# Attention softmax of a two-layer encoder: masks added by the matrix engine, one maximum per head, scale moved into the exponential

## The chip, the cores and the metric

The kernel runs on the 8 cores of one Trainium2 chip. A core has a matrix engine (TensorE, PE in the profile, with its weight loads as PEld), a vector engine (VectorE, DVE), a scalar engine (ScalarE, ACT), a general engine (GpSimd, POOL) and a queue that issues the transfers (SyncE, SP). Each engine works through its own list of instructions in order, and semaphores tie the lists together. All cores run the same program on different data and exchange nothing. The time is the device time of the slowest core in microseconds (us).

## The reference

Two sequences of 256 tokens go through the same two-layer encoder. What matters here is the attention of one layer: 16 heads of 64 columns, 8 of them global (kind 0) and 8 with a window and a sink (kind 1).

```python
def global_axial_attention(q, k, v, q_gain, k_gain, ang2d):
    q = apply_rope(rms_norm(q, q_gain, QK_EPS), ang2d) * (HEAD_DIM ** -0.5)
    k = apply_rope(rms_norm(k, k_gain, QK_EPS), ang2d)
    ...
        s = jnp.einsum('bqkgd,bskd->bkgqs', qblk, k)
        p = jax.nn.softmax(s, axis=-1)
        return jnp.einsum('bkgqs,bskd->bqkgd', p, v)

def window_sink_attention(q, k, v, sink, ang1d):
    q = apply_rope(q, ang1d) * (HEAD_DIM ** -0.5)
    ...
        s = jnp.where(mask, s, -jnp.inf)          # |query - key| <= 128
        m = jnp.maximum(jnp.max(s, -1, keepdims=True), sink_l)
        e = jnp.exp(s - m)
        denom = jnp.sum(e, -1, keepdims=True) + jnp.exp(sink_l - m)
        return jnp.einsum('bkgqs,bskd->bqkgd', e / denom, vblk)
```

After it come an output projection, a layer norm, a gated convolution with two large products, a gate, and the next layer.

## The kernel before

Cores 0 to 3 take the first sequence, cores 4 to 7 the second. Every core computes the first layer (`l == 0` in the code) for all 256 tokens, as two tiles of 128 rows, and the second layer only for its own quarter (66 rows with a halo). The products of layer 0 are made of three fp32r products each, from weights split into a high and a low part (`w_hi` by ACT, `w_lo` by POOL or DVE). One list, `PLAN`, written out by `plan()` from `layer_0_steps()` and its like, fixes the order of steps; each engine walks it and takes the steps that are its own. Splits of weights for later products stand in the list between attention steps.

The attention of layer 0 is 16 groups, one per head; a group `g` has the two row tiles of one head (`parts(l, g)`), groups 0 to 7 are of kind 0 and 8 to 15 of kind 1. Its steps go through the engines like this:

- `scores`: PE makes a 128x512 bank of PSUM, 256 key columns for each row tile, from four matmuls (L1508 and L1509: the keys' high and low part against stacked queries).
- `max`: DVE, for each row tile, runs one custom instruction on 128x256 (L1181) that adds the mask (kind 1) or a zero (kind 0), multiplies by minus the scale, writes the result back into PSUM and keeps the smallest value in an accumulator, which a second, short instruction then reads out into `neg_max`. Kind 0's scale is the query's inverse norm `rq`, one number per row; kind 1's is a constant, and its accumulator starts from minus the sink.
- `exp`: ACT exponentiates both halves (L897) with `scale=-1.0`, `neg_max` as bias, and the row sums accumulated into `den`; kind 1 has a short exponential of the sink ahead (L892).
- `norm`: DVE adds the sink's part (L1191), takes the reciprocal (L1193), and POOL multiplies the 128x512 probabilities by it (L807).
- `probs_t`, `probs_copy`, `pv`: PE transposes (L1519), ACT or DVE copies to SBUF (L907, L1201), PE multiplies by the values (L1535).
- `heads_hi`, `heads_lo`: ACT squares and scales the head's output (L921, L922), DVE makes its low part (L1207), POOL adds squares (L796).

`attention_steps` orders them: in round `g` come scores `g + 1` or `g + 2`, then max `g`, norm `g - 1`, copies of `g - 3`, exp `g`, the heads of earlier groups, then transposes of `g - 2`. Fillers in it hold the rotation of the queries of kind 1 (`rotate`, L1026 to L1082, and the query splits L878 and L1163), the first products of the output projection (`outa`, on PE) and splits. The weights' transfers are issued by SP (L707) as their places come free.

Of the kernel before, what the change touches and what calls it, by code (L numbers as in the profile page):

```python
# [418 lines left out]
def encoder(nc, x_seq, p_seq, p_own, weights, vectors, rows, columns, rope, mask, select, place, y_own):  # L419
    with ExitStack() as ctx:  # L420
        def sb(name, shape, dt=F32):
            return ctx.enter_context(nc.sbuf_tensor(name, shape, dt))
# [58 lines left out]
        cols = sb("cols", [P, DEPTH, COLS])  # L481
        rope_sb = sb("rope_sb", [P, 4, 3, HD])
        rope_a = sb("rope_a", [P, 4, 3, HD])
        masks = sb("masks", [P, 3, SEQ])
        sel = sb("sel", [P, TT, R])
        place_sb = sb("place_sb", [P, R + 1])
        ident = sb("ident", [P, P])
        mean_of = sb("mean_of", [P, P])
        ones = sb("ones", [P, 1])
        zero = sb("zero", [P, 1])  # L490
# [30 lines left out]
        norm2_landed = [landing(f"norm2_landed{l}") for l in range(DEPTH)]  # L521
        y_stored = landing("y_stored")
        const_made = landing("const_made")

        w_hi_done = signal("w_hi_done", "split")
        lo_pool = signal("lo_pool", "split", only=lambda s: not lo_on_vector(s[2]))
# [291 lines left out]
        def _(act):  # L818
            for step in PLAN:
# [60 lines left out]
                elif kind == "exp":  # L880
# [3 lines left out]
                    if g >= 4:  # L884

                        act.wait_ge(*turned_full.after(("probs_t", l, g - 4)))
                    two = parts(l, g)
                    if two[0][0]:

                        for i, (_, h, t) in enumerate(two[:1] if l == 0 else two):  # L890
                            out, at = (sink_e[0:n, g % 2, :], slice(0, TT)) if l == 0 else (sink_e[0:n, g % 2, i:i + 1], slice(0, 1))
                            ins = act.activation(out, neg_max[0:n, 1, at, h], ACT.Exp,  # L892
                                                 bias=gains[0:n, l, 2 * HD + h:2 * HD + h + 1], scale=1.0)
                        ins.then_inc(sink_done.sem, 1)
                    for i, (k, h, t) in enumerate(two):
                        at = slice(i * 256, (i + 1) * 256)
                        ins = act.activation(probs[0:n, g % 4, at], ps[0:n, score_bank(l, g), at], ACT.Exp,  # L897
                                             bias=neg_max[0:n, k, t, h:h + 1], scale=-1.0, accum_out=den[0:n, k, t, h:h + 1])
                    ins.then_inc(exp_done.sem, 1)
                elif kind == "probs_copy" and step[2] % 2 == 0:  # L900
                    g = step[2]
# [6 lines left out]
                elif kind == "heads_hi":  # L908
# [10 lines left out]
                    elif l and b == 0:  # L919
# [2 lines left out]
                    act.activation(outputs(l)[0][:, j, :], ps[:, bank, 0:n], ACT.Identity, bias=zero[:, :],  # L922
                                   scale=o_gain(l, k, b)).then_inc(o_hi_done.sem, 1)
                elif kind == "p_split":
                    (bank,) = BANKS["p_t", l]
                    act.wait_ge(*turned_full.after(("p_t", l)))
                    src = ps[:, bank, :].rearrange("p (k n) -> p k n", k=KP)
# [50 lines left out]
        def _(dve):  # L978
# [135 lines left out]
            for step in PLAN:  # L1114
# [51 lines left out]
                elif kind == "max":  # L1166
                    g = step[2]
                    n = ROWS[l]
                    if g == 0:
# [2 lines left out]
                        dve.tensor_scalar(neg_rq[0:n, 0:TILES[l], :], rq[0:n, 0:TILES[l], :], -1.0, None, ALU.mult)  # L1172
                        dve.drain()
                    dve.wait_ge(*sc_full.after(("scores", l, g)))
                    for i, (k, h, t) in enumerate(parts(l, g)):
                        row = ps[0:n, score_bank(l, g), i * 256:(i + 1) * 256]
                        if k == 0:
                            added, scale, least = zero[0:n, 0:1].to_broadcast([n, SEQ]), neg_rq[0:n, t, h:h + 1], -MASKED
                        else:
                            added, scale, least = masks[0:n, t if l == 0 else 2, :], -HD ** -0.5, neg_sinks[0:n, h:h + 1]  # L1180
                        ins = dve.tensor_tensor_reduce(row, row, added, scale, least, ALU.add, ALU.min, neg_max[0:n, k, t, h:h + 1])  # L1181
# [150 lines left out]
        def _(pe):  # L1332
# [96 lines left out]
            for step in PLAN:  # L1429
# [65 lines left out]
                elif kind == "scores":  # L1495
# [9 lines left out]
                    for i, (k, h, t) in enumerate(parts(l, g)):  # L1505
                        out = ps[0:n, bank, i * 256:(i + 1) * 256]
                        q = queries(l)[:, k * HEADS + h, q_cols(l, t)]
                        pe.matmul(out, q, k_split[:, k, 0, h // 4, :], start=True, stop=False, skip_group_check=True)  # L1508
                        ins = pe.matmul(out, q, k_split[:, k, 1, h // 4, :], start=False, stop=True, skip_group_check=True)  # L1509
                    ins.then_inc(sc_full.sem, 1)  # L1510
                elif kind == "probs_t":
                    g = step[2]
# [315 lines left out]
```

## Time and profile before

| what | value |
|---|---|
| median of three runs | 524.59 us (522.19 to 538.89) |
| the profiled execution's own time | 527.63 us |
| span of its slowest core, core 2 | 524.9 us |
| spans of the eight cores | 514.7 to 524.9 us |
| mean granted TensorE clock, core 2 | 0.956 |
| busy on core 2: PE, DVE, ACT, POOL | 479.0, 243.5, 215.5, 240.2 us |

The profiled execution lies 2.7 us above its span: that is what stands around the first and the last instruction. A busy time adds up whole instructions from start to end, so two instructions of one engine that overlap in its pipeline count twice; start times tell what an instruction takes from the next one. Every row below is of core 2.

### The profile page before, as it was taken

The page shows a single profiled execution, that of the slowest core. Times are in us where ns is not written, and L with a number is a line of the kernel's source. Part 1 is how long each engine was busy: PE and PEld are TensorE (multiplying, and loading weights), DVE is VectorE, ACT ScalarE, POOL GpSimd, SP SyncE. Part 2 cuts the span into 40 slices and gives each one's busy share as a digit, 9 for nine tenths or more (in the row PEclk, how much of TensorE's full clock was granted, in tenths as well). Part 3 has the DMA queues.
Part 4 walks back from the last instruction along what each step waited for, and adds up shares of the span by engine and source line. Part 5 has one row for each costly group of instructions (what it writes and reads, how often), then busy time and mean ns, then how long its engine had stood idle before and what let it go on. Part 6 is the DMA issues. An engine that isn't in the chain of part 4 may idle for free.

```text
span 524.9 us, 8598 instructions; the slowest of 8 cores (514.7 to 524.9 us)
## 1 busy us (share of the span) xinstructions
PE 479.0 (91%) x3323; PEld 374.6 (71%) x3323; DVE 243.5 (46%) x525; ACT 215.5 (41%) x419; POOL 240.2 (46%) x146
## 2 busy tenths in 40 slices
PE   6599758899999999999999999989978999999983
PEld 6488645678789999999999888877364345447641
DVE  3874787756576453442345321385372331033203
ACT  1445378745446455555555433221274010223200
POOL 2748449638699868658673534441134000000000
PEclk9999898999999999999999999999966979999996
DMA  7978403124355966565465555879992769999970
GB/s 231 278 242 275 122 0 122 40 81 162 120 201 177 317 211 203 170 201 191 165 196 173 194 177 210 282 248 303 324 335 84 248 182 297 294 337 342 317 271 21
DMA packets 31365, 109.47 MB, mean 209 GB/s; under 512 B 3613, under 2 KB 4701, under 8 KB 31325
## 3 DMA queue, kind: packets, MB, share of 16 engines
q1 hardware_dynamic: 31325, 108.93, 64.7%
q8 instruction: 26, 0.43, 0.3%
q14 instruction: 14, 0.11, 0.1%
HBM read 108.65 MB, written 0.26 MB: 207 GB/s over the span
## 4 chain that ended last, share of the span: by engine, by line
PE 72%; DMA 10%; DVE 6%; ACT 5%; POOL 3%; issue 2%; DVEq 1%; SPq 0%; POOLq 0%; ACTq 0%
PE ps L1385 16%; PE ps L1386 16%; PE ps L1387 16%; DMA raw<-in_weights_dram 10%; PE ps L1420 6%; PE ps L1415 6%; PE ps L1653 5%; POOL w_lo L813 2%; ACT probs L897 2%; PE ps L1535 2%; PE ps L1519 1%; ACT w_hi L827 1%; PE ps L1648 1%; DVE ps L1181 1%; PE ps L1463 1%
## 5 line engine op out<-in xcount | busy, mean ns | idle before, releaser
L813 POOL TENSOR_TENSOR w_lo<-raw,w_hi 128x1024 fp32r<-128x1024 f32 x78 | 192.2, 2480 | 78.2 <-ACT w_hi L827 77.3
L827 ACT ACTIVATE w_hi<-raw 128x1024 fp32r<-128x1024 f32 x100 | 105.3, 1057 | 94.4 <-PE ps L1387 69.6
L1386 PE MATMUL ps<-xt_lo,w_hi 128*128 128x256 f32 x352 | 99.6, 283 | 0.0
L1387 PE MATMUL ps<-xt_hi,w_lo 128*128 128x256 f32 x352 | 99.6, 283 | 0.0
L1385 PE MATMUL ps<-xt_hi,w_hi 128*128 128x256 f32 x352 | 99.6, 283 | 0.0
L1385 PEld LDWEIGHTS ps<-xt_hi,w_hi 128*128 128x128 f32 x352 | 67.6, 192 | 0.0
L1386 PEld LDWEIGHTS ps<-xt_lo,w_hi 128*128 128x128 f32 x352 | 67.6, 192 | 0.0
L1387 PEld LDWEIGHTS ps<-xt_hi,w_lo 128*128 128x128 f32 x352 | 67.6, 192 | 0.0
L783 POOL TENSOR_TENSOR ln_r<-ln_r,half_neg 128x1 f32<-128x1 f32 (+1 forms) x8 | 4.4, 555 | 116.3 <-DVE ln_r L1103 97.7
L1119 DVE TENSOR_TENSOR w_lo<-raw,w_hi 128x1024 fp32r<-128x1024 f32 x22 | 33.2, 1508 | 52.6 <-ACT w_hi L827 52.5
L1385 PE MATMUL ps<-w_hi,xt_hi 128*128 128x512 f32 x96 | 39.5, 411 | 3.1 <-DVE xt_lo L1141 1.4
L807 POOL TENSOR_TENSOR probs<-probs,den 128x512 f32<-128x512 f32 (+1 forms) x24 | 24.9, 1043 | 32.6 <-DVE den L1193 32.6
L1281 DVE SCALAR_TENSOR_TENSOR h_new<-ps,cols,h_new 128x255 f32<-128x255 f32 x44 | 21.2, 482 | 39.9 <-ACT h_new L955 38.3
L1386 PE MATMUL ps<-w_lo,xt_hi 128*128 128x512 f32 x96 | 38.4, 400 | 0.0
L1387 PE MATMUL ps<-w_hi,xt_lo 128*128 128x512 f32 x96 | 38.3, 398 | 0.0
L1387 PE MATMUL ps<-w_hi,h_lo 128*128 128x512 f32 x88 | 34.9, 396 | 0.0
L1385 PE MATMUL ps<-w_hi,h_hi 128*128 128x512 f32 x88 | 34.9, 396 | 0.0
L1386 PE MATMUL ps<-w_lo,h_hi 128*128 128x512 f32 x88 | 34.9, 396 | 0.0
L970 ACT ACTIVATE h_new<-h_new 128x256 f32<-128x256 f32 (+1 forms) x28 | 11.6, 414 | 41.3 <-DVE h_new L1281 32.2
L897 ACT ACTIVATE probs<-ps,neg_max 128x256 f32<-128x256 f32 (+1 forms) x48 | 22.2, 474 | 9.9 <-DVE neg_max L1181 9.8
L1290 DVE SCALAR_TENSOR_TENSOR h_new<-ps,cols,h_new 128x64 f32<-128x64 f32 x44 | 9.5, 277 | 31.9 <-ACT h_new L963 31.4
L1385 PEld LDWEIGHTS ps<-w_hi,xt_hi 128*128 128x128 f32 x96 | 18.8, 195 | 7.6 <-DVE xt_lo L1141 1.6
(208 smaller groups left out, 829.6 us busy)
## 6 DMA issues: line engine op xcount, KB each, us to landing
raw<-in_weights_dram SPq DMA_DIRECT2D x118, 512.0 KB, 4.2
raw_w<-in_weights_dram SPq DMA_DIRECT2D x36, 512.0 KB, 19.1
raw_h<-in_weights_dram SPq DMA_DIRECT2D x15, 512.0 KB, 12.5
raw_xt<-in_weights_dram SPq DMA_DIRECT2D x12, 512.0 KB, 18.6
raw_x<-in_weights_dram SPq DMA_DIRECT2D x6, 512.0 KB, 17.2
raw_p<-in_weights_dram SPq DMA_DIRECT2D x5, 512.0 KB, 6.4
ln_g<-in_vectors_dram SPq DMA_DIRECT2D x4, 512.0 KB, 7.3
ln_b<-in_vectors_dram SPq DMA_DIRECT2D x4, 512.0 KB, 8.6
```

Of the source, the lines that this page charges most:

```text
L807: pool.tensor_tensor(blocks, blocks, den_of(l, g).unsqueeze(2).to_broadcast([ROWS[l], 2, SEQ]), ALU.mult).then_inc(p_norm.sem, 1)
L813: pool.tensor_tensor(w_lo[:, RING_AT[s], :], landing_place(s), w_hi[:, RING_AT[s], :].bitcast(F32), ALU.subtract).then_inc(lo_pool.sem, 1)
L827: act.activation(w_hi[:, RING_AT[s], :], landing_place(s), ACT.Copy).then_inc(w_hi_done.sem, 1)
L897: ins = act.activation(probs[0:n, g % 4, at], ps[0:n, score_bank(l, g), at], ACT.Exp, bias=neg_max[0:n, k, t, h:h + 1], scale=-1.0, accum_ ...
L1119: dve.tensor_tensor(w_lo[:, RING_AT[s], :], landing_place(s), w_hi[:, RING_AT[s], :].bitcast(F32), ALU.subtract).then_inc(lo_dve.sem, 1)
L1281: ins = dve.scalar_tensor_tensor(out=dst, in0=src, scalar=conv_w(l, 2 * a, j), in1=dst, op0=ALU.mult, op1=ALU.add)
L1385: pe.matmul(out, a[0], b[0], start=first, stop=False, skip_group_check=loose)
L1386: pe.matmul(out, a[0], b[1], start=False, stop=False, skip_group_check=loose)
L1387: return pe.matmul(out, a[1], b[0], start=False, stop=last, skip_group_check=loose)
L1415: ins = pe.matmul(ps[0:R, bank, :], left[:, first + i, :], w[:, i, :], start=starts and i == 0, stop=stops and i == 1)
L1420: return [pe.matmul(ps[n * OWN:(n + 1) * OWN, bank, at], left, pair[n], start=first, stop=last) for n in range(2)]
L1653: ins = pe.matmul(ps[32 * c:32 * c + 32, bank, 0:width], xot[:, k, at:at + 32], w[:, ki, c * width:(c + 1) * width], start=first, stop=last)
```

## The change

For layer 0 alone, the step `max` becomes two instructions per head: one plain maximum over both halves of the bank at once (`tensor_reduce` on 128x2x256 from PSUM into a 128x2 tile `largest`), a drain, and one short instruction on 128x2 that turns the two maxima into `neg_max`: `tensor_tensor` with `neg_rq` for kind 0, `tensor_scalar` with the constant scale and minus the sink for kind 1. Nothing is written back to PSUM, so the exponential takes the raw scores and its `scale` becomes the row's `rq` (a pointer to one number per row) for kind 0 and the constant 1/8 for kind 1. For kind 1 the mask is added by PE as a third matmul per row tile: an identity against the mask, both rounded to fp32r. ACT makes those two tiles once, in the step `p_split` ahead of the attention; the rounded mask lies in the place of the mask itself. Layer 1 keeps the old form.

```diff
+        with nc.sbuf_tensor("masks_r", [P, TT, SEQ], F32R) as masks_r:
+            pass
         masks = sb("masks", [P, 3, SEQ])
+        ident_r = sb("ident_r", [P, P], F32R)
+        largest = sb("largest", [P, 2 * HEADS, TT])
...
+                    scales = [(rq[:, t, h:h + 1] if k == 0 else HD ** -0.5) if l == 0 else -1.0 for k, h, t in two]
...
-                                             bias=neg_max[0:n, k, t, h:h + 1], scale=-1.0, accum_out=den[0:n, k, t, h:h + 1])
+                                             bias=neg_max[0:n, k, t, h:h + 1], scale=scales[i], accum_out=den[0:n, k, t, h:h + 1])
...
                 elif kind == "p_split":
+                    if l == 0:
+                        act.wait_ge(fixed_landed, 16 * (5 + DEPTH))
+                        act.activation(ident_r[:, :], ident[:, :], ACT.Copy)
+                        act.activation(masks_r[:, :, :], masks[:, 0:TT, :], ACT.Copy).then_inc(masks_rounded, 1)
...
                     dve.wait_ge(*sc_full.after(("scores", l, g)))
+                    if l == 0:
+                        k, h, _ = parts(l, g)[0]
+                        dve.tensor_reduce(largest[:, g, :], ps[:, score_bank(l, g), :].rearrange("p (q n) -> p q n", q=TT), AX_X, ALU.max)
+                        dve.drain()
+                        if k == 0:
+                            dve.tensor_tensor(neg_max[:, 0, :, h], largest[:, g, :], neg_rq[:, :, h], ALU.mult).then_inc(max_done.sem, 1)
+                        else:
+                            dve.tensor_scalar(neg_max[:, 1, :, h], largest[:, g, :], -HD ** -0.5, neg_sinks[:, h:h + 1], ALU.mult, ALU.min).then_inc(max_done.sem, 1)
+                        continue
...
-                        ins = pe.matmul(out, q, k_split[:, k, 1, h // 4, :], start=False, stop=True, skip_group_check=True)
+                        masked = l == 0 and k == 1
+                        ins = pe.matmul(out, q, k_split[:, k, 1, h // 4, :], start=False, stop=not masked, skip_group_check=True)
+                        if masked:
+                            pe.wait_ge(masks_rounded, 1)
+                            ins = pe.matmul(out, ident_r[:, :], masks_r[:, t, :], start=False, stop=True, skip_group_check=True)
```

On DVE, this is from the norm of group 8 to the norm of group 9, with the maximum of group 10 between them (ISA is the custom instruction and its read). Before:

```order
L1193 RECIPROCAL den<-den 128x2
L1181 ISA ps,neg_max<-ps,masks,neg_sinks 128x256 [waits sc_full]
L1181 ISA neg_max 128x1
L1181 ISA ps,neg_max<-ps,masks,neg_sinks 128x256
L1181 ISA neg_max 128x1
L1191 TENSOR_TENSOR den<-den,sink_e 128x2 [waits sink_done,exp_done]
L1193 RECIPROCAL den<-den 128x2
```

And in the changed kernel (the drain between the two new instructions is no row):

```order
L1212 RECIPROCAL den<-den 128x2
L1187 TENSOR_REDUCE largest<-ps 128x2 [waits sc_full]
L1192 TENSOR_SCALAR neg_max<-largest,neg_sinks 128x2
L1210 TENSOR_TENSOR den<-den,sink_e 128x2 [waits sink_done,exp_done]
L1212 RECIPROCAL den<-den 128x2
```

Four rows became two, in the same place; the other groups read alike. On PE, this is the last group of scores, group 15, between the row sums of squares of the first eight heads (`ones`) and the output projection (`w_hi`, `o_hi`). Before:

```order
L1544 MATMUL ps<-ones,o_squares 128x1 [waits squares_summed,pt_dve]
L1544 MATMUL ps<-ones,o_squares 128x1
L1508 MATMUL ps<-k_split,q_stack 128x256 [waits exp_done]
L1509 MATMUL ps<-k_split,q_stack 128x256
L1508 MATMUL ps<-k_split,q_stack 128x256
L1509 MATMUL ps<-k_split,q_stack 128x256
L1385 MATMUL ps<-w_hi,o_hi 128x512 [waits lo_pool,o_split,exp_done]
```

And in the changed kernel:

```order
L1567 MATMUL ps<-ones,o_squares 128x1 [waits squares_summed,pt_dve]
L1567 MATMUL ps<-ones,o_squares 128x1
L1527 MATMUL ps<-k_split,q_stack 128x256 [waits exp_done]
L1529 MATMUL ps<-k_split,q_stack 128x256
L1532 MATMUL ps<-masks_r,ident_r 128x256 [waits masks_rounded]
L1527 MATMUL ps<-k_split,q_stack 128x256
L1529 MATMUL ps<-k_split,q_stack 128x256
L1532 MATMUL ps<-masks_r,ident_r 128x256 [waits masks_rounded]
L1404 MATMUL ps<-w_hi,o_hi 128x512 [waits lo_pool,o_split,exp_done]
```

Two matmuls of 256 columns joined the four, and all that follows on PE stands behind them; groups 8 to 14 gained the same two. On ACT, this is from the step `p_split` (`pt_hi`) to the first exponential. Before:

```order
L867 ACTIVATE squares<-ps 128x512 [waits qk_ss,w_used]
L929 ACTIVATE pt_hi<-ps 128x512 [waits turned_full]
L878 ACTIVATE q_stack<-ps 64x4x128 [waits turned_full]
L878 ACTIVATE q_stack<-ps 64x4x128
L878 ACTIVATE q_stack<-ps 64x4x128 [waits turned_full]
L878 ACTIVATE q_stack<-ps 64x4x128
L897 ACTIVATE probs,den<-ps,neg_max 128x256 [waits max_done]
```

And in the changed kernel:

```order
L872 ACTIVATE squares<-ps 128x512 [waits qk_ss,w_used]
L933 ACTIVATE ident_r<-ident 128x128 [waits fixed_landed]
L934 ACTIVATE masks_r<-masks 128x512
L939 ACTIVATE pt_hi<-ps 128x512 [waits turned_full]
L883 ACTIVATE q_stack<-ps 64x4x128 [waits turned_full]
L883 ACTIVATE q_stack<-ps 64x4x128
L883 ACTIVATE q_stack<-ps 64x4x128 [waits turned_full]
L883 ACTIVATE q_stack<-ps 64x4x128
L903 ACTIVATE probs,den<-ps,neg_max,rq 128x256 [waits max_done]
```

The two roundings stand ahead of `p_split` and of the query splits, and the exponential of kind 0 reads one more operand, `rq`.

## Rows read from the trace of the kernel before

**Rows 1.** Stretches of core 2: us, busy time (instructions) of PE, PEld, DVE, ACT, POOL, clock, DMA.

```profile
61.00:72.00 11.00, 8.47 (x56) 6.92 (x54) 9.41 (x28) 5.54 (x19) 3.13 (x3) 1.00 0.00 0
...
80.00:97.00 17.00, 13.03 (x89) 9.16 (x88) 12.24 (x45) 13.95 (x46) 14.94 (x13) 0.91 0.37 119
97.00:116.00 19.00, 19.00 (x105) 14.23 (x106) 11.91 (x29) 11.10 (x26) 7.30 (x10) 1.00 0.17 56
116.00:345.00 229.00, 228.31 (x1500) 208.62 (x1499) 104.08 (x150) 113.26 (x157) 154.68 (x66) 1.00 0.60 197
```

**Rows 2.** The chain that ended last, 61 to 97 us: start, us, what.

```profile
62.39 1.03 ACT probs L897 x4
...
76.22 2.36 POOL w_lo L813
...
80.82 1.93 PE ps L1535 x8
```

**Rows 3.** Groups by line and shape, whole span: count, then busy us, mean ns.

```profile
L1181 DVE CUSTOM_DVE_ANT_0 ps<-ps,masks,neg_sinks 128x256 f32<-128x256 f32 x16 | 7.1, 484 | 0.0
...
L922 ACT ACTIVATE o_hi<-ps,zero,cols 128x256 fp32r<-128x256 f32 x8 | 4.6, 575 | 0.0
...
L921 ACT ACTIVATE o_squares<-ps 128x256 f32<-128x256 f32 x8 | 3.1, 389 | 3.5 <-PE ps L1535 3.5
```

**Rows 4.** Timeline of DVE: start, us, what; an earlier reduction, then the first maximum.

```profile
44.07 0.69 DVE L1054 TENSOR_REDUCE rq<-squares 128x8 f32<-128x512 f32 x1 [0.17 <-issue]
44.84 0.17 DVE L1057 TENSOR_SCALAR rq<-rq 128x8 f32<-128x8 f32 x1
...
61.40 0.49 DVE L1181 CUSTOM_DVE_ANT_0 ps<-ps,zero,neg_rq 128x256 f32<-128x256 f32 x1 [1.34 <-PE ps L1509]
61.81 0.14 DVE L1181 DVE_READ_ACCUMULATOR2_ANT neg_max<- 128x1 f32 x1
61.81 0.49 DVE L1181 CUSTOM_DVE_ANT_0 ps<-ps,zero,neg_rq 128x256 f32<-128x256 f32 x1
```

**Rows 5.** Timeline of ACT; in brackets idle time before it and what ended it.

```profile
57.23 1.20 ACT L878 ACTIVATE q_stack<-ps 64x512 fp32r<-64x512 f32 x2 [3.58 <-PE ps L1493]
...
82.77 0.39 ACT L921 ACTIVATE o_squares<-ps 128x256 f32<-128x256 f32 x1 [0.41 <-PE ps L1535]
...
83.50 0.29 ACT L892 ACTIVATE sink_e<-neg_max,gains 128x2 f32<-128x2 f32 x1
...
87.81 0.34 ACT L892 ACTIVATE sink_e<-neg_max,gains 128x2 f32<-128x2 f32 x1
```

**Rows 6.** Timeline of POOL.

```profile
34.10 8.10 POOL L813 TENSOR_TENSOR w_lo<-raw,w_hi 128x1024 fp32r<-128x1024 f32 x3
...
80.54 2.36 POOL L813 TENSOR_TENSOR w_lo<-raw,w_hi 128x1024 fp32r<-128x1024 f32 x1
...
85.75 2.37 POOL L813 TENSOR_TENSOR w_lo<-raw,w_hi 128x1024 fp32r<-128x1024 f32 x1
```

**Rows 7.** Timeline of DVE, three instructions that run while POOL works.

```profile
38.43 1.43 DVE L1057 TENSOR_SCALAR rk<-rk 128x2 f32<-128x2 f32 x1
...
85.97 0.48 DVE L1181 CUSTOM_DVE_ANT_0 ps<-ps,masks,neg_sinks 128x256 f32<-128x256 f32 x1
...
87.27 0.87 DVE L1191 TENSOR_TENSOR den<-den,sink_e 128x2 f32<-128x2 f32 x1 [0.35 <-ACT probs L897]
```

**Rows 8.** Timeline of PE: values' products, a wait, the scores of group 15.

```profile
80.75 1.98 PE L1535 MATMUL ps<-probs_t,v_buf 128*64 128x256 f32 x8
...
84.87 1.08 PE L1535 MATMUL ps<-probs_t,v_buf 128*64 128x256 f32 x8
...
89.27 0.63 PE L1519 MATMUL ps<-ident,probs 128*128 128x128 f32 x4 [1.72 <-POOL probs L807]
...
97.05 0.28 PE L1509 MATMUL ps<-k_split,q_stack 128*128 128x256 f32 x1
97.17 0.28 PE L1508 MATMUL ps<-k_split,q_stack 128*128 128x256 f32 x1
```

More of the change, by code:

```diff
@@ L523, in encoder @@
         const_made = landing("const_made")
+        masks_rounded = landing("masks_rounded")
         w_hi_done = signal("w_hi_done", "split")
```

## The prediction, made before the run

> **What bounds the kernel now.** I read the stretches first, then the chain that ended last inside them, then the timelines of the engines on it. The stretch of 61 to 97 us is the only one that the change touches. In its first part DVE is the fullest engine (9.41 of 11.00 us), in its last part POOL and ACT are (14.94 and 13.95 of 17.00) [rows 1]. No engine is full all the time: the reader is to see a chain that hops from a maximum on DVE to an exponential on ACT, through POOL and PE, and back [rows 2]. From 97 us on PE has no gap at all (19.00 of 19.00, then 228.31 of 229.00) [rows 1], so whatever the attention of layer 0 gains or loses moves everything behind it by the same amount, up to layer 1, whose steps and transfers hang on the same PE work. I carry a shift one to one to the end.
>
> **The maximum on DVE.** By busy time a head costs two custom instructions of 0.48 [rows 3] and two reads of 0.14, 1.25 us. That is the wrong measure: the custom instructions of one head start at 61.40 and 61.81 [rows 4], so each keeps DVE from the next one for 0.41 us and a head for 0.82, since the end of one overlaps the next. The trace shows a reduction over 512 numbers a row, 0.69 us, with a drain and a short instruction 0.77 after its start; that one takes 0.17 [rows 4]. Taken over, the new pair keeps DVE for 0.77 plus some 0.1, about 0.86 a head, and the result is there 0.94 after the start. Before, ACT began 0.99 after the first custom instruction (61.40 to 62.39) [rows 2, 4]. So neither DVE's load nor the delay changes: +0.04 a head. The exponential of 62.39 is the first of three that the chain has ahead of 76.22 [rows 2], those of groups 0, 2 and 4, each behind its maximum: **+0.1 us**. The reduction of the trace reads SBUF, the new one PSUM, which no row shows for a reduction. I bound it by one custom instruction on half the data (0.48) and by two (0.97) and take 0.69, the row with the same operation and size. The ends are worth -0.2 and +0.3 on each of three maxima: -0.6 to +0.9.
>
> **The exponential's scale.** For kind 0 the scale is now a pointer. ACT's square without pointers takes 389 ns on 128x256 from PSUM, its scaling with two pointers, bias and scale, 575 [rows 3]: 93 ns for each. The old exponential has the bias pointer already, so 93 ns come on top, in 16 instructions. Groups 0, 2 and 4 lie on the chain (six instructions): **+0.56 us**. Groups 5 to 7 end in ACT's wait of 0.41 for PE ahead of 82.77 [rows 5], which swallows them; should that wait go, they cost the same again. Bounds are 0 and 186 ns for each, 0 to +1.1 us. For kind 1 the scale stays a constant, at no cost.
>
> **The short instruction and POOL.** Here the change adds a wait. Where POOL works on a long weight split, short DVE instructions on SBUF don't run: a `tensor_scalar` on 128x2, 0.17 elsewhere, took 1.43 from 38.43 to 39.86 [rows 4, 7] inside POOL's three splits from 34.10 [rows 6]; a `tensor_tensor` on 128x2 took 0.87 from 87.27 to 88.14, and POOL's split ended at 88.12 [rows 6, 7]. The custom instruction at 85.97 ran in the same split at its usual 0.48 [rows 7]. The new short instruction has the forms of the held ones. For group 10 the reduction would start at 85.97 and the short instruction at 86.74, inside the split of 85.75 to 88.12. It would end at 88.14 like the one that waited there, so ACT's sink exponential of group 10, at 87.81 now [rows 5], would start near 88.2: **+0.4 us** on ACT, which has no gap there. Behind the short instruction on DVE stand the sink's sum and the reciprocal of group 9, which are held to 88.14 today. Group 8's short instruction falls into the split of 80.54 to 82.90 [rows 6], but ACT comes to it only at 83.50 [rows 5], so that one is hidden. The bounds of this term are 0 and a whole split, 2.37.
>
> The Trainium skill has the rule for this, on the page SBUF — State Buffer, section Who interferes with whom: `tensor_reduce` never contends on this chip, while two SBUF inputs, or the two-port mode that `tensor_scalar` can enter, share an exclusively locked port pair with GpSimd, and the issue order decides who blocks. By that rule the sum below is 525.9; without a hold it would be 525.5. The held rows agree with it.
>
> **The masks on PE.** A matmul of 256 columns in the scores starts 0.12 us after the one before it (97.05, 97.17) [rows 8], so eight groups gain 0.24 each. Seven of them fall into stretches where PE waits for others, such as the 1.72 us before 89.27 [rows 8], and the maximum they delay has been waiting in its bank, since scores run one or two groups ahead. The eighth, group 15, stands where PE has no gap any more: **+0.24 us**, twice that at the lower clock.
>
> **The roundings on ACT.** Two copies of 128x128 and 128x512, at most 0.6 each going by the 575 ns for half as much with two pointers [rows 3]. They stand before the query splits, and ACT idles for 3.58 us ahead of 57.23 [rows 5]: nothing. If that cover were gone it would be up to 1.2. The transfers they wait for fed DVE's tables long before. No transfer is added or moved, and SP's queue is untouched.
>
> **The sum** is 0.1 + 0.56 + 0.4 + 0.24 = +1.3 us. The profiled execution's own 527.63 (its span of 524.9 and 2.7 around it) would become 528.9. The median of the runs shown is 524.59, 3.0 lower, and the forecast is made from it: **525.9 us**. A measurement of this kernel tells about 2%, 10.5 us, from no change; this is an eighth of that.
>
> **Rivals.** *Hidden altogether*: the chain of the attention has other waits beside each of these terms (ACT's 0.41, PE's 1.72), and they take the small additions up. Time 524.6. For it speaks that the additions on DVE and PE lie beside ACT's work in the last part; against it that ACT is busy for 13.95 of 17.00 us there and takes two of the four terms itself.
>
> *The vector engine is relieved after all*: if the busy time is the true cost, a head goes from 1.25 to 0.86, 0.39 less, and in the DVE-bound part six heads give 2.3 us: 525.9 - 2.3 = 523.6, or 522.3 with the other terms hidden. The start times of the custom instructions speak against it; that DVE is 9.41 of 11.00 busy there speaks for it.
>
> *Slower through POOL*: if POOL's next instruction goes ahead of a held short one, the hold lasts for that one too. The place is groups 7, 8 and 10, whose short instructions come while POOL runs splits and norms back to back; each would wait one split more, 2.37, less ACT's 0.41 of idle time: 7.1 - 0.4 + 0.9 of the other terms gives 532.2. It decides at the boundary between two POOL instructions: at 88.12 the held row came in 0.02 later although POOL went on at once, which speaks against it.
>
> *The clock*: in the stretch of 80 to 97 us the granted clock is 0.91 [rows 1], and the same eight products of values take 1.98 us at 80.75, on the chain [rows 2], and 1.08 at 84.87 [rows 8]. A few tenths more or less of waiting on PE before it may lose or spare this: 0.9 either way, on top of any case.
>
> **How the numbers follow.** Chances: 0.5 for the forecast (525 to 528), 0.2 for hidden, 0.15 for the relief, 0.15 for the holds. The range goes from the relief with the clock spared, 522.3 - 0.9, to the holds less a little, **521.5 to 531.5**; what lies outside is the far end of the two last cases. To be faster by over 2% the time would have to fall under 514.1, and no term reaches that: 0.02. Slower by over 2% is 535.1 and more, the holds with the clock and the roundings uncovered: 0.03. Within: 0.95.
>
> **What would show it.** In the profile after, the reduction on PSUM should take 0.69 and the short instruction 0.17, with a few of 0.5 to 2 that end with a POOL instruction. The exponentials of kind 0 should take some 93 ns more than those of kind 1. From the first score to the last one of group 15 it should take 1 to 1.5 us more than now, with DVE's busy time some 6 us lower and its part of the chain no shorter. The prediction is wrong if short instructions wait for two POOL instructions, if a reduction on PSUM takes 0.6 or less, or if the chain in the first part no longer goes through DVE.

## The result, and the profile after

The changed kernel takes 530.94 us (median of 12 runs, 525.13 to 577.65) where the kernel before, on the same chip, takes 523.69 (12 runs, 522.17 to 538.89). Some executions are longer because one die runs at a lower clock, so every ratio here is that of the undisturbed ones, and the one trace that shows this, of the kernel with 5 and 3 products, is read only up to layer 1's own rows, ahead of which its cores agree to 0.2 us. The ratio is 1.0107, 95% interval 1.0072 to 1.0142: 5.6 us more (3.8 to 7.4). That is inside the stated range and inside 2%, on the side forecast, but above the 525 to 528 us that had half the chance, and four times the +1.3 us of the sum. The profiled execution took 530.14 us; its slowest core is core 2 again, with a span of 528.3 (524.9 before).

**What came as worked out.** The groups of core 2 by line and shape (count, busy us, mean ns of one, idle time before):

```profile
L1187 DVE TENSOR_REDUCE largest<-ps 128x2 f32<-128x512 f32 x16 | 10.9, 680 | 1.8 <-PE ps L1529 1.7
L903 ACT ACTIVATE probs<-ps,neg_max,rq 128x256 f32<-128x256 f32 x16 | 8.9, 561 | 8.9 <-DVE neg_max L1190 8.9
...
L903 ACT ACTIVATE probs<-ps,neg_max 128x256 f32<-128x256 f32 x16 | 7.3, 466 | 0.0
L1192 DVE TENSOR_SCALAR neg_max<-largest,neg_sinks 128x2 f32<-128x2 f32 x8 | 5.3, 668 | 0.6
...
L1190 DVE TENSOR_TENSOR neg_max<-largest,neg_rq 128x2 f32<-128x2 f32 x8 | 2.8, 355 | 0.6
```

A reduction from PSUM takes 0.68, as the one of [rows 4] from SBUF did. The exponentials with the pointer (`rq` among their inputs) take 95 ns more than those without, where [rows 3] had given 93; the Trainium skill, page ScalarE: Activation LUTs, section What ACT_TABLE_LOAD costs, has about 93 ns for a per-partition pointer, and the rows agree. The short instructions have a mean of 0.67 and 0.36, far above the 0.16 (`tensor_tensor`) and 0.23 (`tensor_scalar`) of a single undisturbed one; the prediction had 0.17 for both. Their timeline on DVE, which answers to [rows 4, 7]:

```profile
66.80 0.69 DVE L1187 TENSOR_REDUCE largest<-ps 128x2 f32<-128x512 f32 x1 [1.73 <-PE ps L1529]
67.56 0.16 DVE L1190 TENSOR_TENSOR neg_max<-largest,neg_rq 128x2 f32<-128x2 f32 x1
...
87.20 1.90 DVE L1192 TENSOR_SCALAR neg_max<-largest,neg_sinks 128x2 f32<-128x2 f32 x1
...
92.95 1.37 DVE L1192 TENSOR_SCALAR neg_max<-largest,neg_sinks 128x2 f32<-128x2 f32 x1
...
98.95 0.23 DVE L1192 TENSOR_SCALAR neg_max<-largest,neg_sinks 128x2 f32<-128x2 f32 x1
```

The two held ones end at 89.10 and 94.32. POOL's timeline, which answers to [rows 6], has its splits ending at 89.07 and 94.30, and its next instruction at 89.03 and 94.26:

```profile
86.72 2.35 POOL L818 TENSOR_TENSOR w_lo<-raw,w_hi 128x1024 fp32r<-128x1024 f32 x1 [0.28 <-ACT w_hi L832]
89.03 2.04 POOL L812 TENSOR_TENSOR probs<-probs,den 128x512 f32<-128x512 f32 x2
...
91.91 2.39 POOL L818 TENSOR_TENSOR w_lo<-raw,w_hi 128x1024 fp32r<-128x1024 f32 x1
94.26 2.04 POOL L812 TENSOR_TENSOR probs<-probs,den 128x512 f32<-128x512 f32 x2
```

A held instruction comes in at the boundary although POOL goes on at once. In all eight cores of the changed kernel every held one ends 0.02 or 0.03 us behind the end of the POOL instruction that it came into, so no hold there lasts for two. The section of the Trainium skill that the prediction cites (SBUF — State Buffer, Who interferes with whom) has whoever issues first keep the shared port pair for that whole instruction, and these rows agree. ACT's timeline, which answers to [rows 5], shows the roundings hidden ahead of an idle time of 4.40, and the sink's exponential of group 10 waiting 0.40 for the held maximum, the term of the forecast:

```profile
55.46 0.31 ACT L933 ACTIVATE ident_r<-ident 128x128 fp32r<-128x128 f32 x1
55.66 0.63 ACT L934 ACTIVATE masks_r<-masks 128x512 fp32r<-128x512 f32 x1
...
62.24 1.19 ACT L883 ACTIVATE q_stack<-ps 64x512 fp32r<-64x512 f32 x2 [4.40 <-PE ps L1512]
...
94.36 0.30 ACT L898 ACTIVATE sink_e<-neg_max,gains 128x2 f32<-128x2 f32 x1 [0.40 <-DVE neg_max L1192]
```

**What did not.** PE's timeline on core 2 behind the attention. Before, the same products of head group 4 stood at 95.36, after waits of 1.19 and 1.06, and took 1.08:

```profile
93.67 0.63 PE L1519 MATMUL ps<-ident,probs 128*128 128x128 f32 x4 [1.19 <-POOL probs L807]
95.36 1.08 PE L1535 MATMUL ps<-probs_t,v_buf 128*64 128x256 f32 x8 [1.06 <-DVE probs_t L1201]
...
97.64 0.39 PE L1386 MATMUL ps<-w_lo,o_hi 128*128 128x512 f32 x1
97.87 0.39 PE L1387 MATMUL ps<-w_hi,o_lo 128*128 128x512 f32 x1
```

And after the change:

```profile
100.75 0.63 PE L1542 MATMUL ps<-ident,probs 128*128 128x128 f32 x4 [1.61 <-POOL probs L812]
102.43 1.98 PE L1558 MATMUL ps<-probs_t,v_buf 128*64 128x256 f32 x8 [1.05 <-DVE probs_t L1220]
...
107.06 0.63 PE L1405 MATMUL ps<-w_lo,o_hi 128*128 128x512 f32 x1
107.49 0.63 PE L1406 MATMUL ps<-w_hi,o_lo 128*128 128x512 f32 x1
...
109.60 0.48 PE L1404 MATMUL ps<-w_hi,o_hi 128*128 128x512 f32 x1
109.92 0.40 PE L1405 MATMUL ps<-w_lo,o_hi 128*128 128x512 f32 x1
```

The wait ahead of the transposes is 1.61 instead of 1.19, and then everything on PE, the products of values, the last scores, the first output products, is slow until 109.60: a product starts 0.43 after the one before it (107.06, 107.49), not 0.23 (97.64, 97.87). Those are the two levels of the clock, 1.2 and 2.4 GHz. The stretches of core 2, which answer to [rows 1] (us, busy time and count of PE, PEld, DVE, ACT, POOL, granted clock, DMA):

```profile
102.50:122.00 19.50, 19.50 (x99) 14.08 (x99) 11.48 (x26) 9.24 (x26) 7.08 (x8) 0.83 0.08 28
122.00:345.00 223.00, 222.31 (x1478) 203.94 (x1477) 98.89 (x144) 113.94 (x159) 152.22 (x65) 1.00 0.57 189
```

The same work had the clock at 1.00 in [rows 1]. PE has no gap there, so each lost part counts in full.

To separate this from the direct costs I take two stages of every core, from PE's rows: from the first to the last of the 32 score products that read the stacked queries, and from there to the first product that selects layer 1's own rows. For core 6 after the change the first stage is 59.0 to 97.3:

```profile
L1527 PE MATMUL ps<-k_split,q_stack x32: 277/288/415, 59.0 to 97.3; 128*128 128x256 f32 x32
```

The first of these products comes 55.9 to 66.1 us behind the start of its core, and these stages leave that out. The stage times are differences of printed start times, good to 0.1 us. A core has "fallen" where the granted clock of the 12 us behind the last score is under 0.92; it is 1.00 in all others, the cores whose "clock holds". The clock of those can be lower for a while earlier: over the whole first stage it is 0.96 on core 6. Each line is one profiled execution of 8 cores, and the ratio is that of the whole kernel to the kernel before, from many runs.

| kernel | first to last score, clock holds | the same, fallen | last score to own rows: holds / fallen | fallen cores | mean of both stages | ratio |
|---|---|---|---|---|---|---|
| before | 36.3 to 36.5 (one 38.1) | 37.2 | 257.1 / 259.5 | 1 of 8 | 294.1 | 1 |
| changed | 38.3 | 39.3 to 39.9 | 257.1 / 258.3 to 259.4 | 6 of 8 | 297.8 | 1.0107 |

(The 38.1 is core 1, whose clock is 0.50 from 77.0 to 83.8 us, inside the attention.) So the change has a direct cost of **1.9 us** (38.3 against 36.4), and a fallen clock costs a core some 1.3 us in the first stage and 1.8 in the second, **about 3.1 us**, in six cores instead of one. Both together, 5.0 us, are what a fallen core has lost; the program ends with its slowest core, and the measured 5.6 (3.8 to 7.4) is in line with that.

### The profile page after: what moved, and what is told of

Same layout as the page of the kernel before. It is cut to its first block, busy times and chain, and to the rows that moved or that the text cites. A ratio compares the mean times of both kernels' runs of the same rounds, so it can differ in the third digit from the quotient of the medians.

```text
span 528.3 us, 8616 instructions; the slowest of 8 cores (515.7 to 528.3 us)
## 1 busy us (share of the span) xinstructions
PE 480.8 (91%) x3339; PEld 379.0 (72%) x3339; DVE 248.1 (47%) x493; ACT 217.7 (41%) x421; POOL 239.2 (45%) x146
## 4 chain that ended last, share of the span: by engine, by line
PE 73%; DVE 7%; DMA 7%; ACT 4%; POOL 3%; DVEq 2%; issue 2%; SPq 0%; POOLq 0%; ACTq 0%
PE ps L1404 16%; PE ps L1406 16%; PE ps L1405 16%; PE ps L1439 8%; DMA raw<-in_weights_dram 7%; PE ps L1434 6%; PE ps L1676 5%; POOL w_lo L818 2%; PE ps L1558 2%; ACT probs L903 1%; PE ps L1542 1%; DVEq L1188 1%; ACT w_hi L832 1%; PE ps L1671 1%; PE ps L1482 1%
## 5 line engine op out<-in xcount | busy, mean ns | idle before, releaser
L1404 PE MATMUL ps<-w_hi,xt_hi 128*128 128x512 f32 x96 | 39.8, 415 | 2.6 <-issue 1.0
L1300 DVE SCALAR_TENSOR_TENSOR h_new<-ps,cols,h_new 128x255 f32<-128x255 f32 x44 | 21.2, 482 | 40.4 <-ACT h_new L965 38.7
L1406 PEld LDWEIGHTS ps<-w_hi,xt_lo 128*128 128x128 f32 x96 | 18.7, 195 | 4.1
```

Source lines behind the costliest of these rows:

```text
L1300: ins = dve.scalar_tensor_tensor(out=dst, in0=src, scalar=conv_w(l, 2 * a, j), in1=dst, op0=ALU.mult, op1=ALU.add)
L1404: pe.matmul(out, a[0], b[0], start=first, stop=False, skip_group_check=loose)
L1406: return pe.matmul(out, a[1], b[0], start=False, stop=last, skip_group_check=loose)
```

## The experiments

Theory 1: the larger part of the loss is the clock's, which falls because PE waits longer ahead of the last products. Theory 2: the changed softmax costs its time directly. Theory 3: the masks on PE cost the time.

### The clock: keep PE busy in the two waits

The first kernel puts products that nobody reads into PE's two late waits:

```
+            def stay_warm(rounds):
+                for _ in range(rounds):
+                    pe.matmul(ps[:, HEAD, 384:384 + P], ident[:, :], ident[:, :], start=True, stop=True, ...)
...
+                    stay_warm({**{10: 12}}.get(g, 0) if l == 0 else 0)     # ahead of the transposes of group 10
+                    stay_warm({**{4: 8}}.get(j, 0) if l == 0 else 0)       # ahead of the products of head group 4
```

> The changed kernel with 20 idle matmuls (identity on identity, 128x128) on PE, 12 ahead of the transposes of group 10 and 8 ahead of the values' products of head pair 4, the two places where PE waits before the last scores. The results are untouched. Theory 1, the clock: most of the loss comes from PE falling to the lower clock in these waits and keeping it for the last scores and the first output products (6 of 8 cores there, 1 of 8 before). It expects the granted clock of all cores at 1.00 from the last scores on, 257.2 us from the last scores to layer 1 (258.7 after the change on the mean core, 257.2 to 257.5 before), 38.3 us from the first to the last scores instead of 39.3, and a time of 1.002 to 1.005 of before. Theory 2, the sum of the direct terms (holds by POOL, the scale pointer, the masks) is itself larger than worked out and the clock is an accompaniment: it expects 1.009 to 1.012, unchanged.

Ratio 1.0023 (0.9973 to 1.0073). The clock is 1.00 behind the last score in all eight cores, with 257.2 us behind it, but the first stage is 39.8 to 39.9 everywhere. PE's timeline on core 0 shows why: 24 passes of 0.12 run from 91.48 to 94.32, and 16 more to 96.55, past the point at which the waits would have ended, so they cost some 1.5 us themselves.

```profile
91.48 2.84 PE L1449 MATMUL ps<-ident 128*128 128x128 f32 x24
94.60 1.95 PE L1449 MATMUL ps<-ident 128*128 128x128 f32 x16
96.48 1.08 PE L1565 MATMUL ps<-probs_t,v_buf 128*64 128x256 f32 x8
```

The clock and the second stage are as theory 1 expected, but its 38.3 us for the first stage was missed, so this run doesn't price the fall, and the ratio is neither a gain nor a loss that can be told from none. The next kernel has 5 and 3 of them (`{10: 5}`, `{4: 3}`).

> The changed kernel with matmuls that nobody reads on PE in the two late waits, as in the first experiment, but fewer: 5 ahead of the transposes of group 10 and 3 ahead of the products of head group 4 (about 0.22 us each, so 1.1 and 0.7 us, inside waits of 1.61 and 1.05). Theory 1: they no longer run past the waits, so 38.3 us from first to last score in most cores (the changed kernel has 39.3 to 39.9 in the six cores with a fallen clock and 38.3 in the other two), 257.1 behind it, clock 1.00 after the last score in at least 6 of 8 cores, and 2.5 to 3.5 us less than the changed kernel for the mean core. Theory 2: no change to the time. If the part of the wait that stays empty (0.5 and 0.35 us) is enough to lose the clock, the falls stay and the time is the changed kernel's.

Now the first stage is 38.2 to 38.4 in all eight cores, the second 257.1 to 257.2, and the clock behind the last score is 1.00 in all. PE's timeline of core 1: the waits that remain are 0.40 and 0.45, and the products of values take 1.08.

```profile
97.32 1.28 PE L1449 MATMUL ps<-ident 128*128 128x128 f32 x10
99.00 0.66 PE L1548 MATMUL ps<-ident,probs 128*128 128x128 f32 x4 [0.40 <-POOL probs L812]
99.49 0.83 PE L1449 MATMUL ps<-ident 128*128 128x128 f32 x6
100.77 1.08 PE L1565 MATMUL ps<-probs_t,v_buf 128*64 128x256 f32 x8 [0.45 <-DVE probs_t L1220]
```

The stages sum to 295.4, 2.4 below the changed kernel; the expectation of 2.5 to 3.5 was a little high. The ratio is 1.0051 (1.0027 to 1.0075), 2.7 us above the kernel before and about half of the change's loss, though the ends of the two intervals still overlap a little. Nothing of the softmax was touched: what is left is the direct cost, and theory 2 cannot explain what went.

### The reverse: the kernel before with a longer wait

```
+        unread = sb("unread", [P, 3, TT])
...
+                            if l == 0 and g == 11:
+                                for extra in range(3):
+                                    ins = act.activation(unread[:, extra, :], neg_max[0:n, 1, at, h], ACT.Exp,
+                                                         bias=gains[0:n, l, 2 * HD + h:2 * HD + h + 1], scale=1.0)
```

> The kernel before with one change: in the first layer ACT makes three more small exponentials (128x2, into a buffer that nothing reads) ahead of group 11, some 0.2 us each, so that PE's wait ahead of the transposes of that group grows from 1.19 us to about 1.8, the length that it has in the changed kernel (1.61). Nothing of the changed softmax is in it. Theory 1 (the loss is mostly the clock's, which falls when PE waits a little longer ahead of the last products): about 0.6 us of direct delay, and in most cores (5 or more of 8, where the kernel before has 1) a granted clock under 0.9 in the 12 us after the last score, with 258 to 259.5 us from the last score to layer 1's own rows instead of 257.1, so 2 to 4 us more for the whole. Theory 2 (the changed softmax costs its time directly): 37.0 us from first to last score instead of 36.4, 257.1 behind it, no more cores with a fallen clock than before, and 0.6 us more for the whole. A rival within theory 1: the clock follows the length of the attention stretch as a whole and not this wait; then no core falls either, as in theory 2.

The first stage is 37.0 in six cores, 0.6 above before, as worked out. Five of eight cores have fallen, with 258.6 to 259.3 us behind the last score; the other three have 257.1. The added instructions on ACT and the waits of PE, on core 5:

```profile
94.74 0.65 ACT L897 ACTIVATE unread<-neg_max,gains 128x2 f32<-128x2 f32 x3
```

```profile
96.04 0.63 PE L1524 MATMUL ps<-ident,probs 128*128 128x128 f32 x4 [1.16 <-POOL probs L808]
98.28 1.37 PE L1540 MATMUL ps<-probs_t,v_buf 128*64 128x256 f32 x8 [1.61 <-DVE probs_t L1206]
...
101.88 0.63 PE L1391 MATMUL ps<-w_lo,o_hi 128*128 128x512 f32 x1
102.31 0.63 PE L1392 MATMUL ps<-w_hi,o_lo 128*128 128x512 f32 x1
```

The pause lengthened the later of the two waits (1.61, with 1.16 ahead of it), not the one that I had named, and the clock fell all the same, without any of the change: a fall needs nothing of the changed softmax. Nor does it follow the length of the attention stretch, the rival named above: five cores fall here at a first stage of 37.0 us, and none does in two kernels below that have 37.1 and 37.2. The whole kernel moved by 1.0030 (0.9997 to 1.0062), 1.6 us, less than the 2 to 4 expected and not resolved from none; the stages, 295.4 against 294.1, say 1.3.

### The direct cost: which kind, and which instruction

The new form for kind 0 alone, then for kind 1 alone (with its masks on PE); the edits only add a condition on the kind.

> The new form for kind 0 alone; kind 1 has the custom instructions of before and no masks on PE. Theory 1: the scale pointer and the one hold at group 6 remain, 0.5 to 1 us on the first half, the end of the attention waits as before, lower clock at the end in at most 3 of 8 cores: 1.001 to 1.004 of before. Theory 2: kind 0 carries half of the direct terms, 1.005. Theory 3: 1.000 to 1.001.

> The new form for kind 1 alone, with the masks on PE; kind 0 has the custom instructions of before. Theory 1: the holds of groups 8 to 10 are there (1 us on the chain), the end waits longer than before and the lower clock stands there in 5 or more of 8 cores: 1.006 to 1.010 of before, most of the loss. Theory 2: 1.005. Theory 3: 1.008 to 1.011.

Kind 0 alone: 37.1 to 37.2 us in three cores, 38.8 to 38.9 in five. None has fallen behind the last score, but all lose the clock for a while inside the attention, and where they lose it goes with the difference: on core 0, one of the five, it is 0.50 from 82.0 to 88.7 us; on core 3, one of the three, from 83.8 to 87.2 and again from 94.1 to 97.4, as long in all. Kind 1 alone: 37.4 to 37.5 in the three cores where the clock holds, 38.8 to 40.4 and 258.1 to 259.0 in the five fallen ones, about 3 us apart within one kernel and one execution. The direct costs are +0.8 and +1.1, together the 1.9 of the change. Ratios 0.9998 (0.9951 to 1.0045) and 1.0043 (0.9990 to 1.0096) settle no sign; both lie below what theory 1 expected (1.001 to 1.004 and 1.006 to 1.010). The longest first stage, 40.4 on core 4 of kind 1 alone, has the one hold that outlasts a boundary: a short instruction that started at 85.01, 0.05 ahead of POOL's next split (85.06 to 87.43), waited for that split too and took 2.45.

Next, kind 0 with a constant in place of the pointer, so that each row's factor is left out of its scores:

```
-                    scales = [(rq[:, t, h:h + 1] if k == 0 else HD ** -0.5) if l == 0 else -1.0 ...]
+                    scales = [HD ** -0.5 if l == 0 else -1.0 ...]
...
+                            dve.tensor_scalar(neg_rq[...], rq[...], 0.0, -HD ** -0.5, ALU.mult, ALU.add)
```

> The changed kernel with a constant scale in the exponentials of kind 0 instead of the pointer (the factor of each row is left out of kind 0's scores, so the output is not the reference's). It sizes the pointer's term, which the prediction put at 0.56 us on the path (bounds 0 and 1.1). If it is so: 37.7 to 37.8 us from first to last score in cores whose clock holds, instead of 38.3, and exponentials of kind 0 that take some 95 ns less (466 instead of 561). Theory 1: the late waits of PE stay as long as in the changed kernel, so 3 to 7 cores still lose the clock after the last score, with 258 to 259.5 us behind it. Theory 2: 257.1 us behind it in all cores. If the pointer is hidden: 38.3 us as in the changed kernel.

37.6 us where the clock holds instead of 38.3: the pointer costs **0.7**, the forecast had 0.56. Three cores have fallen (258.7 to 259.1 behind the last score). All 32 exponentials stand in one group now:

```profile
L903 ACT ACTIVATE probs<-ps,neg_max 128x256 f32<-128x256 f32 x32 | 14.8, 471 | 9.1 <-DVE neg_max L1193 9.1
```

Its ratio stays at 1.0095 (1.0057 to 1.0134), more than its stages alone give (295.9, 1.8 above before): its slowest core, at 528.0, is one of the three, but that does not explain the gap.

Then kind 1 without the short instruction: the queries carry the factor -1/8, the masks are added positive, and a minimum over the scores goes straight into the exponential's bias (the sink is left out of the shift, which changes the shift and not the softmax). First beside the new kind 0, then beside the old one:

```
-                            ins = act.activation(queries(l)[half, heads, q_cols(l, t)], src, ACT.Copy)
+                            ins = act.activation(queries(l)[half, heads, q_cols(l, t)], src, ACT.Copy,
+                                                 scale=-HD ** -0.5 if l == 0 and c == "qb" else 1.0)
...
+                        if k == 1:
+                            dve.tensor_reduce(neg_max[:, 1, :, h], ps[:, score_bank(l, g), :].rearrange(...), AX_X, ALU.min).then_inc(max_done.sem, 1)
+                            continue
```

> The changed kernel in which kind 1 has no short instruction: the split of its queries carries minus 1/8, the mask is positive, and one minimum over the bank goes straight into the shift; the sink no longer enters the shift, which leaves the softmax the same. The masks on PE stay, and so does all of kind 0. Theory 1 in its first half (short instructions of kind 1 are held by POOL, which lengthens PE's wait and drops the clock): none of groups 8 to 15 held, 0.6 to 0.9 us less from first to last scores, lower clock at the end in at most 3 of 8 cores, time 1.001 to 1.005 of before. Theory 3, the masks on PE cost the time: 1.008 to 1.012, since all 16 mask matmuls are still there.

> Kind 0 as in the kernel before (two custom instructions, a constant scale), kind 1 with the masks added by PE and the minimum straight into the exponential's bias (no short instruction; the queries carry the factor -1/8 and the sink stays out of the shift). From the parts: 36.4 us from first to last score before, about -0.1 to -0.2 for kind 1 in this form (37.1 with both forms, 37.2 with kind 0 alone in its new form), and +0.24 of masks in group 15 is already inside. Theory 1: 36.2 to 36.4 us, 257.1 behind it, clock 1.00 after the last score in all cores, a sum near 293.4, which is 0.5 to 1 us less than before (294.1), since one core in eight of the kernel before loses some 3 us to the clock. Theory 2 (direct costs alone): the same stretch, so this run does not tell the two apart; it is there for a version that beats both. If the masks on PE cost something that their own 0.24 us do not show, 36.8 or more.

With the new kind 0: 37.1 to 37.2 us in every core, no core fallen, ratio 0.9946 (0.9894 to 0.9998). The masks are on PE here as in the change, so theory 3 falls. Taking the short instruction of kind 1 out gives back 1.2 of the 1.9 us (38.3 to 37.1), more than the 0.6 to 0.9 expected. A hold is still there, on another instruction, the sink's sum of group 9 on DVE, and the chain of this core (core 6) passes it:

```profile
90.10 0.67 DVE L1193 TENSOR_REDUCE neg_max<-ps 128x2 f32<-128x512 f32 x1
91.46 1.72 DVE L1218 TENSOR_TENSOR den<-den,sink_e 128x2 f32<-128x2 f32 x1 [0.69 <-ACT probs L904]
```

But the maximum of group 10 (at 90.10) is ready ahead of it: ACT's sink exponential of that group starts 27.1 us behind the core's first score, and 28.3 on core 6 of the changed kernel.

With the old kind 0: 36.2 to 36.3 us and 257.1 to 257.2 in every core, no core fallen, stages 293.4, the lowest of all; the ratio 0.9992 (0.9963 to 1.0021) is no change that can be measured. Each of the two beats the changed kernel; only the first has an interval below 1, and just so.

In the changed kernel the hold is on the chain of waits, which the chain of core 6, whose clock held, shows (start, us, what):

```profile
85.13 2.16 DVE neg_max L1192
...
87.31 0.03 ACT sink_e L898
...
87.52 1.00 ACT probs L903 x4
```

POOL's split there runs from 84.87 to 87.25, and ACT's sink exponential waits 0.76 for the held maximum, not 0.40 as on core 2, where ACT comes to it later; it starts 28.3 and 28.2 us behind the first score of its core.

### All kernels side by side

| kernel | first to last score, clock holds | fallen cores | late waits of PE on one core (third last, second last, last) | mean of both stages | ratio |
|---|---|---|---|---|---|
| kind 1 direct, old kind 0 | 36.2 to 36.3 | 0 | 1.53, 0.42, 1.03 | 293.4 | 0.9992 |
| before | 36.3 to 36.5 | 1 | 1.72, 1.19, 1.06 | 294.1 | 1 |
| kind 1 direct, new kind 0 | 37.1 to 37.2 | 0 | 1.54, 0.42, 1.03 | 294.3 | 0.9946 |
| new kind 0 alone | 37.2 | 0 | 0.61, 1.70, 1.07 | 295.3 | 0.9998 |
| change, 5 and 3 products in the waits | 38.2 to 38.4 | 0 | 1.53, 0.40, 0.45 | 295.4 | 1.0051 |
| before with a pause | 36.9 to 37.0 | 5 | 1.99, 1.12, 1.61 | 295.4 | 1.0030 |
| change, constant scale | 37.6 | 3 | 1.54, 1.60, 1.07 | 295.9 | 1.0095 |
| new kind 1 alone | 37.4 to 37.5 | 5 | 1.54, 1.95, 0.69 | 296.7 | 1.0043 |
| change, 12 and 8 products in the waits | 39.8 to 39.9 | 0 | 1.53, filled, filled | 297.0 | 1.0023 |
| changed | 38.3 | 6 | 1.53, 1.61, 1.05 | 297.8 | 1.0107 |

The ratios carry about 0.4% either way and do not follow the stages in each line; the stages, within a trace, tell the parts apart. Filling the waits took the falls away, lengthening one brought them, and the two kernels with a short second last wait have none. The falls are counted in one execution of each kernel, but the median of the granted clock, over all cores and all executions behind the ratios, goes the same way, if less sharply: 0.960 to 0.962 in the three kernels with five or six fallen cores, 0.964 in the one with three, 0.964 to 0.968 in the five with none, 0.963 and 0.965 in two series of the kernel before. The length of a single wait isn't all: the new kind 0 alone has 1.70 and 1.07 in five cores and none of them falls there; they had lost the clock earlier in the attention, and their third last wait is short (0.61).

## Why the prediction was wrong in its size

The median, 530.94, lies inside the range of 521.5 to 531.5 by luck: its upper end came from holds over two POOL instructions (532.2), which the changed kernel does not have, and what brought the time near that end was the clock, to which the prediction gave 0.9.

**The clock** is the term that failed. The prediction saw the same products take 1.98 and 1.08 at the two levels and made of it "0.9 either way, on top of any case", a single slow group of products, and left it out of the sum. The runs show 3.1 us for a core that falls: not only those products but the last scores and the output products behind them run at 1.2 GHz, on a PE that has no gap to absorb it. And it does not go either way alike: the change lengthens the waits on which it hangs, so six cores fall instead of one, and the slowest of eight decides.

**The holds and the masks**, 0.4 and 0.24 forecast, cost 1.1 together (kind 1 alone), and 1.2 goes when the short instruction does. The hold itself has the forecast size where POOL's split stands as before: with kind 1 alone the sink's exponential of group 10 starts 27.5 us behind the first score (core 5), before 27.1 (core 2). In the changed kernel that split starts 25.8 us behind the first score instead of 25.0 (core 2), since kind 0 has cost its time by then, and the hold ends later by as much.

What the sum left out is a second hold behind it. DVE and POOL, which both read SBUF here, meet again at DVE's own weight split ahead of group 11. On core 2 before, and then after the change:

```profile
90.04 1.22 DVE L1119 TENSOR_TENSOR w_lo<-raw,w_hi 128x1024 fp32r<-128x1024 f32 x1 [0.69 <-ACT w_hi L827]
90.28 1.58 POOL L796 TENSOR_TENSOR o_squares<-o_squares 128x256 f32<-128x256 f32 x1 [0.16 <-issue]
...
96.46 0.73 POOL L801 TENSOR_TENSOR o_squares<-o_squares 128x256 f32<-128x256 f32 x1 [0.16 <-issue]
96.54 1.73 DVE L1129 TENSOR_TENSOR w_lo<-raw,w_hi 128x1024 fp32r<-128x1024 f32 x1 [0.94 <-ACT w_hi L832]
```

In these rows, whichever starts first, the other takes longer: 1.58 for 0.73 of POOL before, 1.73 for 1.22 of DVE after, 0.5 on the chain. DVE's split starts first in seven of eight cores before and in all cores of the two kernels whose kind 1 has no short instruction; POOL starts first in all eight cores of the changed kernel and in seven with kind 1 alone. In those seven the sink's exponential of group 11 starts 32.3 to 32.4 us behind the first score, in the seven of before 31.4 to 31.5, so 0.9 of the 1.1 are these two holds; the 0.2 that come after it would be the masks', a difference that no run takes alone. "Slower through POOL" as forecast, with three short instructions that each wait for two POOL instructions, is refuted: in the changed kernel none does.

**The pointer**: 0.7 for 0.56 forecast, inside its bounds, from 95 ns for 93. **The maximum** of kind 0 is then the rest of 0.8, about the 0.1 forecast: "the vector engine is relieved" is refuted. **Hidden altogether** is too, by 1.9 us of direct cost; from the first to the last score the prediction had expected 1 to 1.5 us more, and it is 1.9 where the clock holds and 2.9 to 3.5 where it has fallen. The reduction on PSUM (0.68 for 0.69) and the hidden roundings came as worked out.

**DVE's busy time**, forecast some 6 us lower, rose from 243.5 to 248.1. A held instruction counts as busy for the whole of its hold, and the statement ahead of the prediction that overlapping instructions count twice was wrong: from 61.40 to 63.10, where eight custom instructions and reads overlap in the kernel before, the view of stretches gives 1.70 us of busy time in 1.70.

**One to one to the end** was not exact: 3.7 us more at layer 1's own rows became 2.4 in the mean span (519.1 to 521.5), since the first score came 0.4 earlier on average and the cores took 37.6 instead of 38.4 us from layer 1's own rows to its last score, a stage that lies between 36.4 and 39.0 in every kernel here.

## What to carry to other kernels

Before adding tenths of a microsecond to a chain that PE waits for, look at what PE does behind the wait: if it then works without a gap, a longer wait can cost the clock of that work, several times the wait itself, and a few idle products in the wait keep it. A short two-input or scalar instruction on DVE next to long POOL instructions should be priced at what is left of POOL's instruction when it comes, on each core, and a shift of a few tenths can turn round which of two long instructions on DVE and POOL waits for the other. The better edit writes the reduction straight to where it is read. Stages of every core, taken between two rows of the same engine, tell a cost of 0.5 us apart where whole times can't.

## What the runs showed that I had not expected

Cores with the same waits differ: in the changed kernel core 4 has 1.55, 1.60 and 1.05 and falls, core 6 has 1.53, 1.61 and 1.05 and does not:

```profile
88.70 0.63 PE L1542 MATMUL ps<-ident,probs 128*128 128x128 f32 x4 [1.55 <-POOL probs L812]
94.00 0.63 PE L1542 MATMUL ps<-ident,probs 128*128 128x128 f32 x4 [1.60 <-POOL probs L812]
95.68 1.98 PE L1558 MATMUL ps<-probs_t,v_buf 128*64 128x256 f32 x8 [1.05 <-DVE probs_t L1220]
```

```profile
88.40 0.63 PE L1542 MATMUL ps<-ident,probs 128*128 128x128 f32 x4 [1.53 <-POOL probs L812]
93.70 0.63 PE L1542 MATMUL ps<-ident,probs 128*128 128x128 f32 x4 [1.61 <-POOL probs L812]
95.39 1.08 PE L1558 MATMUL ps<-probs_t,v_buf 128*64 128x256 f32 x8 [1.05 <-DVE probs_t L1220]
```

So, by these counts, a wait changes how many cores fall, not whether a given one does; what decides in a single core stays open. And three of the five fallen cores of the kernel with a pause did their products of values at the full clock (1.08) and fell only behind the last score, at 1.5 us instead of about 3.
